# The triangular inversion's levels as one loop on TensorE, with waits counted from a register

### What does this kernel compute?

```python
def step(S, xs):
    r_t, w_t, k_t, v_t, kk_t, a_t = xs
    sa = jnp.einsum("bhvk,bhk->bhv", S, kk_t)
    S = (S * w_t[:, :, None, :] - sa[..., None] * (kk_t * a_t)[:, :, None, :]
         + v_t[..., None] * k_t[:, :, None, :])
    return S, jnp.einsum("bhvk,bhk->bhv", S, r_t)
```

### Which lines change?

On TensorE the five levels, unrolled before, become one `Fori` loop, and the counts that the waits look for are computed from the loop's register. The first level had no wait on `s_pc` and the later ones had one: all have it now, and VectorE adds one to both `s_pc` semaphores ahead of the first pass, so that all counts are one higher. Ahead of each of the four `quads` calls of a level stands a new matmul, `hold`, that multiplies 32 columns of the identity by the whole identity (128 columns, float32) into the bank that the call then overwrites.

```diff
@@ -869,6 +869,9 @@
             pe.wait_ge(S["cons2"], 16 * NCONS2)
+
+            def hold(bank):
+                mm(bank[0:32, 0:P], ident[:, 0:32], ident[:, :])
 
             def quads(out, l, r):
 
@@ -968,14 +971,15 @@
-                for l in range(1, LEVELS):
+                with pe.Fori(0, LEVELS - 1) as it:
                     for d, j in pair:
-                        pe.wait_ge(s_x[d], NX * p + 2 * l)
-                        if l > 1:
-                            pe.wait_ge(s_pc[d], NP * p + l - 1)
+                        pe.wait_ge(s_x[d], 2 * it + (NX * p + 2))
+                        pe.wait_ge(s_pc[d], it + (NP * p + 1))
+                        hold(bk(d, 0))
                         quads(bank_block(bk(d, 0)), blocks(AM[d], 0), blocks(XM[d])).then_inc(s_p[d], 1)
                     for d, j in pair:
-                        pe.wait_ge(s_pc[d], NP * p + l)
+                        pe.wait_ge(s_pc[d], it + (NP * p + 2))
+                        hold(bk(d, 2))
                         quads(bank_block(bk(d, 2)), blocks(PM[d]), blocks(XT[d])).then_inc(s_d[d], 1)
@@ -1725,6 +1729,9 @@
+            for d in range(2):
+                ve.sem_inc(s_pc[d], 1)
+
             for p, pair in enumerate(pairs):
```

### What did one profiled run look like?

How to read it: one execution, slowest core, us unless ns; L and a number is a source line. 1 busy time by engine, 2 the same in 40 slices (tenths; PEclk the granted TensorE clock), 3 DMA queues, 4 the chain that set the end, 5 groups by cost and what they waited for, 6 DMA issues and landing times.

```text
span 1606.1 us, 26114 instructions
## 1 busy us (share of the span) xinstructions
PE 1451.2 (90%) x10008; PEld 690.7 (43%) x10009; DVE 523.9 (33%) x976; ACT 262.0 (16%) x514; POOL 100.1 (6%) x191
## 2 busy tenths in 40 slices
PE   4899998988977949999989999989999998998993
PEld 1677666677773443333323323323333332332331
DVE  3564644787887551111010111101101111010126
ACT  0332433231302110111110101101101111110110
POOL 1000000000001000000000000000000000000021
PEclk8899999999998959999999999999999999999997
DMA  9556835000017659999999999999999999999995
GB/s 363 207 178 242 342 125 199 2 3 10 25 48 247 245 227 403 421 421 422 421 422 421 421 422 420 422 421 421 422 421 421 422 421 421 421 421 415 421 406 189
DMA packets 97928, 510.78 MB, mean 318 GB/s; under 512 B 14752, under 2 KB 17072, under 8 KB 45160
## 3 DMA queue, kind: packets, MB, share of 16 engines
q1 hardware_dynamic: 82680, 480.08, 73.7%
q10 hardware_dynamic: 10336, 17.18, 2.9%
q0 software_dynamic: 4848, 12.59, 2.1%
HBM read 491.03 MB, written 22.71 MB: 320 GB/s over the span
## 4 chain that ended last, share of the span: by engine, by line
PE 64%; DMA 15%; DVE 10%; SPq 7%; issue 3%; ACT 1%; POOL 0%; DVEq 0%; ACTq 0%; POOLq 0%
PE bank L719 51%; PE bank L723 10%; SPq L596 6%; DMA ring<-w_moe_in 5%; DMA work<-w_moe_in 3%; DMA spare<-w_moe_in 3%; PE bank L726 3%; DMA zbuf<-w_ada 1%; DVE work L2068 1%; DMA work<-rows_d,dest 1%; DVE work L1788 1%; DVE work L1767 1%; DVE work L2069 1%; DVE work L1791 1%; ACT work L1243 1%
## 5 line engine op out<-in xcount | busy, mean ns | idle before, releaser
L719 PE MATMUL bank<-work 64*64 64x64 f32 (+3 forms) x5134 | 516.8, 353 | 34.8 <-DMA work<-w_moe_in 8.9
L719 PE MATMUL bank<-ring,work 128*64 128x512 f32 (+1 forms) x1376 | 353.2, 607 | 16.3 <-DMA ring<-w_moe_in 10.3
L719 PEld LDWEIGHTS bank<-work 64*64 64x64 f32 (+2 forms) x5134 | 233.8, 136 | 283.9 <-issue 232.0
L2062 DVE TENSOR_SCALAR work<-bank 128x512 f32<-128x512 f32 x39 | 27.0, 692 | 752.6 <-PE bank L719 752.6
L719 PEld LDWEIGHTS bank<-ring,work 128*64 128x64 f32 (+1 forms) x1376 | 115.4, 145 | 224.3 <-issue 192.6
L1243 ACT ACTIVATE work<-bank 128x512 f32<-128x512 f32 (+1 forms) x223 | 110.5, 513 | 540.9 <-PE bank L719 322.5
L723 PE MATMUL bank<-parts 128*128 128x512 f32 (+1 forms) x720 | 167.2, 386 | 2.9 <-DVE parts L449 2.9
L723 PEld LDWEIGHTS bank<-parts 128*128 128x128 f32 x720 | 128.5, 190 | 33.7 <-issue 5.2
L719 PE MATMUL bank<-zbuf,work 64*64 64x64 f32 (+2 forms) x966 | 126.8, 385 | 12.9 <-DMA zbuf<-w_moe_in 4.9
L1469 ACT ACTIVATE work<-work 128x512 f32<-128x512 f32 x39 | 24.6, 631 | 469.3 <-DVE work L2062 469.3
L719 PEld LDWEIGHTS bank<-zbuf,work 64*64 64x64 f32 (+2 forms) x966 | 55.5, 137 | 77.4 <-issue 59.7
(11 more groups left out here) (264 smaller groups left out, 856.9 us busy)
## 6 DMA issues: line engine op xcount, KB each, us to landing
work<-w_moe_in SPq DMA_DIRECT2D x108, 1024.0 KB, 23.5
ring<-w_moe_in SPq DMA_DIRECT2D x84, 1024.0 KB, 25.5
work<-w_moe_out SPq DMA_DIRECT2D x64, 1024.0 KB, 21.0
ring<-w_moe_out SPq DMA_DIRECT2D x44, 1024.0 KB, 20.9
ring<-w_ada SPq DMA_DIRECT2D x11, 2048.0 KB, 7.4
zbuf<-w_moe_in SPq DMA_DIRECT2D x22, 1024.0 KB
first<-w_moe_in SPq DMA_DIRECT2D x21, 1024.0 KB
spare<-w_moe_in SPq DMA_DIRECT2D x21, 1024.0 KB, 23.2
```

The lines of the kernel that those rows point to most:

```text
L719: return pe.matmul(out, l, r, start=start, stop=stop)
L2062: ts(gl, B[0], LIMIT, None, ALU.min).then_inc(S["thd"], 1)
```

### How fast was the old version?

| what | value |
|---|---|
| median of 3 runs | 1610.45 us (1603.2 to 1612.2) |
| the profiled execution's own time | 1607.96 us |
| span of its records | 1606.1 us |
| TensorE busy over the span | 1451.2 us (90%) |
| VectorE busy over the span | 523.9 us (33%) |
| TensorE busy from 308 to 328 us (levels of the first pass) | 17.13 of 20.00 us, granted clock 1.00 |
| VectorE busy in the same stretch | 16.18 of 20.00 us |

### What did the forecast say?

The prediction took the recurrence's own chain of dependent TensorE and VectorE steps to bound the kernel: 1610.5 us plus 6.7 for holds on the ring and 2.4 for register waits gave 1620 us, range 1610 to 1638.

### What happened to the run time?

The kernel now needs 0.85% more time.

| | before | after |
|---|---|---|
| median | 1604.77 us (5 runs, 1603.2 to 1612.2) | 1619.96 us (5 runs, 1618.55 to 1624.5) |
| ratio | 1 | 1.0085, 95% interval 1.0055 to 1.0115 |
| span of the profiled execution | 1606.1 us | 1617.6 us |
| one level of the inversion, from the trace | 4.94 us | 5.92 us |
| recurrence, from the first gram mask to the last output | 185.74 us | 201.34 us |

The change makes the kernel slower: 0.85% of 1604.77 us is 13.6 us, with 8.8 to 18.5 us from the interval. More runs of the kernel before were made beside the changed one, so its median here is 1604.77 us and not the 1610.45 us of three runs.)

The account below looks back on a forecast made before the run.

Parts of the forecast that it names:

- Its sum of 9.1 us: Whole kernel: 6.7 us for two holds a level over 15 levels, plus 2.4 us for the register waits.
- Nothing but the recurrence's ring of TensorE and VectorE bounds the kernel here, and two of four holds lie on it: Recurrence levels: a ring of dependent steps takes 4.94 us a level; two of four added holds lengthen it.
- A hold costs 0.22 us, a quarter of a 512-column product: TensorE in a level: a 128-column hold is estimated at a quarter of a 512-column float32 product's 0.89 us.
- The hold ahead of the first direction's P falls into 0.53 us of idle time and is free: TensorE in a level: this hold fits into idle time 0.53 us long, adding nothing to the ring.
- "free" holds: Holds ahead of first direction's P and second direction's D: hidden in TensorE's idle time and under VectorE's subtraction and transpose.
- Register waits cost a wake-up of 0.04 us each, four a level: Four waits on or near the ring: one more 0.04 us wake-up each, 2.4 us in all.
- The jump back is hidden, and at worst refetches the loop's body each turn for a microsecond or more: TensorE's loop: the jump falls into 0.53 us idle time; refetching would add a microsecond or more a level, 1635 us.
- The shorter code could pay for the holds: Way to no loss: shorter code saves fetching, holds stream during weight loads, waits cost no more; ends near 1608 us.
- The delay reaches the end whole: After the recurrence: all later work, experts' streaming included, starts from its results and buffers, so the whole delay reaches the end.

### Why the prediction came true, and which of its steps did not

The prediction said 1620 us, slower by about 9 us; measured were 1619.96 us, slower by 13.6 us (8.8 to 18.5). The agreement of the two times to the microsecond is luck: the forecast stood on 1610.45 us for the kernel before, whose median is 1604.77 us over five runs. Its sum of 9.1 us lies at the lower end of the interval and is a third below 13.6 us, and two errors in it partly cancel: the holds were put too low and the register waits too high.

In a level TensorE makes the products P and then D for two directions, and VectorE subtracts and transposes in between; the chain of these steps from one level to the next is called the ring below.

**The main cause is the hold matmuls.** The four holds put into the unrolled kernel, without the loop, lift a level from 4.94 to 5.85 us; with the loop and the register waits on top it is 5.92 us. So 0.91 of 0.98 us a level are the holds. Fifteen times 0.98 us make 14.7 us, 13.7 us of them the holds, and the recurrence took 15.6 us longer in the trace; the 0.9 us between were not traced.

- *Nothing but the recurrence's ring of TensorE and VectorE bounds the kernel here, and two of four holds lie on it.* Right for the ring as it was before: with the two holds ahead of the second direction's P and the first direction's D alone a level took 5.75 us against 4.94 us, with the other two alone 5.03 us. With all four in place another ring takes over, as said at the third point.
- *A hold costs 0.22 us, a quarter of a 512-column product.* This is the term that was mis-sized: a hold on the ring measured 0.41 us. A product scaled down by its columns leaves out what doesn't shrink with them. With holds of 4 columns a hold still took 0.15 us to its blocks' start, against 0.34 us with 128 columns; the columns are about 0.18 us, near what the estimate was after, and the rest is the 0.15 us and the wider spacing of the blocks around a hold, about 0.1 us. That 0.22 us fits the columns is itself luck. The row that it was read from shows products of 64 rows at a granted clock of 0.56, while the levels run at 1.00. At 1.00, with the holds narrowed to 4 columns, four products of 128 rows and 512 columns took 3.54 us from their start to that of the next work (352.91), which happens to be 0.89 us each as well:

  ```profile
  349.37 3.70 PE L719 MATMUL bank<-ring,first 128*128 128x512 f32 x8
  ```

  The Trainium skill's page "TensorE: Matmul & The Clock Gate" (Part 3, The mechanism) says that a weight load overlaps with matmuls in flight only where it goes to other rows of the array. The trace agrees as far as it shows: a hold uses all 128 rows, and behind one of 128 columns the blocks' weight loads stand still for 0.20 us, while behind one of 4 columns, which is over sooner, they show no such gap.
- *The hold ahead of the first direction's P falls into 0.53 us of idle time and is free.* Nearly, but the room was smaller than that idle time. Before, the chain went through both directions. A shorter ring runs through the first direction alone: its subtraction and transpose, then three quads calls. With one hold of 0.41 us on it that ring gave 5.03 us, so we estimate it at some 4.6 us without, only about 0.3 us below 4.94 us. So the two "free" holds moved the level by 0.09 us, and with all four in place this ring is the longest, with three holds on it and not two (by the same estimate 4.6 + 3 x 0.41 us, which makes 5.83 us; 5.85 us were measured without the loop).
- *Register waits cost a wake-up of 0.04 us each, four a level.* Too much: one wake-up a level went from 0.04 to 0.12 us, and the levels with and without loop differ by 0.07 us, 1 us over 15 levels, not 2.4 us.
- *The jump back is hidden, and at worst refetches the loop's body each turn for a microsecond or more.* Hidden is right, and no level shows such a price: TensorE starts 0.12 us after the transpose whether it idled 0.20 us before that, as with the holds of 128 columns, or 0.38 us, as with those of 4. The Trainium skill's page "Advanced Engine Details and Errata" (Control Flow Timing) gives a compare-and-branch as about 108 ns, by which one would estimate 1.6 us over 15 turns; no row here shows the branch alone, and the 0.07 us by which a level with the loop is longer leave no room for all of it on the chain.
- *The shorter code could pay for the holds.* It did not. The profile after has fewer code fetches than the one before (50 packets, 0.82 MB there), and the recurrence is still 15.6 us longer. What the saved fetches alone are worth was not measured. The row after, with the queue, its packets, MB and share of time:

```profile
q8 instruction: 38, 0.62, 0.2%
```

- *The delay reaches the end whole.* Through the experts it does, within 0.5 us: from the end of the routing to the end 1005.49 us before and 1004.96 us after. Ahead of them, 4.0 us came back in the profiled execution in the stretch of the routing, 37.18 us before and 33.18 us after, at a granted clock of 0.57 and 0.68. The change touches no work there, and what decides the clock in it stays open (more on it below).

### What carries over to other kernels?

A small matmul put into a dependent chain is not free, and its price isn't its columns alone: here 0.15 us to the next blocks' start were left at 4 columns, and at 128 columns the whole price was 0.41 us, about 0.1 us of it in the wider spacing of the blocks around it. Before adding such an instruction, follow every chain of dependent steps (ring) through the level and note how far the second longest is behind, since an idle gap on one engine is an upper bound of the room and not the room. If a loop needs such matmuls, make them as narrow as possible and put them where the chain doesn't pass: two holds off the ring cost 0.09 us a level, the same number on it 0.81 us.

### What did the hardware show that was not expected?

In the profiled executions the time of the routing follows the granted clock, and this shifts the end by up to 4 us between kernels that are the same there. The three routing products, 16 records each, took 1.97, 3.53 and 3.63 us before and 1.97, 1.97 and 1.99 us after. The third of them in the chain of waits, first before, then after:

```profile
574.64 3.63 PE bank L719 x16
```

```profile
588.30 1.99 PE bank L719 x16
```

Nearly a factor of two: the granted clock is 0.50 over the first of these rows and 1.00 over the second, so of the clock's two levels, 1.2 and 2.4 GHz, the first execution had the lower one here. The stretch that contains them took 36.98 us at 0.58 with four holds and no loop, 33.16 us at 0.68 with the narrow holds in the loop, and 34.82 and 34.87 us at 0.61 with two holds on and off the ring, where only the third product was slow. Before the clock fell TensorE had been busy for 73.11 of 85.07 us at 0.94 in the kernel before and 74.41 of 84.67 us at 0.94 in the one after; within the stretch it works in short pieces with gaps between, 14.59 to 18.65 us in 33.16 to 37.18 us. Which products fall into the slow part differs by execution, and what decides it stays open; it was seen in one profiled execution of each kernel. It does account for 4.0 of the 4.9 us by which the profiled span grew less (11.5 us) than the recurrence and its later start (16.4 us). It also accounts for the 3.2 us between the profiled spans of the kernel with the loop (1617.6 us) and of the one with four holds and no loop (1620.8 us): the latter's recurrence is 0.87 us shorter and its routing stretch 3.80 us longer. Their medians differ by 4.2 us; that this has the same cause, and not in part the longer code, is not shown. The recurrence has such a place too: 512-column products between its first and second pass took 11.5 us at a granted clock of 0.85 in three kernels and 9.9 us at 1.00 in the three others, so 1.7 us must be taken into account where whole recurrences are compared.
